# Two transformer blocks on one core: token halves around three norms, and a finer start

**Trace summary.** How to read it: one execution, slowest core, us unless ns; L and a number is a source line. 1 busy time by engine, 2 the same in 40 slices (tenths; PEclk the granted TensorE clock), 3 DMA queues, 4 the chain that set the end, 5 groups by cost and what they waited for, 6 DMA issues and landing times.

```text
span 2332.0 us, 29348 instructions
## 1 busy us (share of the span) xinstructions
PE 2263.9 (97%) x10344; PEld 1870.7 (80%) x10344; DVE 1520.1 (65%) x1971; ACT 1087.5 (47%) x1520; POOL 164.6 (7%) x178
## 2 busy tenths in 40 slices
PE   8999999999999999999989999989999999999997
PEld 6888787888888888888868887767888888888886
DVE  5445467767777777777766886767777544554555
ACT  5565354544434444334445775645443344434433
POOL 4000000000000000000000885000000000000000
PEclk9999999999999999999989999999999999999999
DMA  6656517778888888888856664666887666666653
GB/s 208 182 177 195 149 38 264 236 249 281 277 283 282 279 276 277 291 278 274 266 196 195 194 185 127 226 226 197 284 278 260 190 190 189 192 191 193 190 180 135
DMA packets 274071, 511.79 MB, mean 219 GB/s; under 512 B 20023, under 2 KB 28389, under 8 KB 273692
## 3 DMA queue, kind: packets, MB, share of 16 engines
q1 hardware_dynamic: 273948, 510.20, 69.1%
HBM read 508.04 MB, written 2.10 MB: 219 GB/s over the span
## 4 chain that ended last, share of the span: by engine, by line
PE 91%; DVE 4%; DMA 2%; ACT 2%; issue 2%; SPq 0%; DVEq 0%; ACTq 0%
PE bank L921 29%; PE bank L923 28%; PE bank L922 28%; DMA raw<-in_w_out 1%; DVE w_lo L1666 1%; PE bank L879 1%; PE bank L1019 1%; PE bank L952 1%; PE bank L939 1%; ACT w_hi L1282 1%; PE bank L893 1%; DMA raw<-in_w_in 0%; ACT ysb L1094 0%; DVE ada_acc L1643 0%; PE bank L828 0%
## 5 line engine op out<-in xcount | busy, mean ns | idle before, releaser
L1666 DVE TENSOR_TENSOR w_lo<-raw,w_hi 128x1024 fp32r<-128x1024 f32 x760 | 935.9, 1235 | 604.3 <-ACT w_hi L1282 594.7
L1282 ACT ACTIVATE w_hi<-raw 128x1024 fp32r<-128x1024 f32 x760 | 802.3, 1059 | 978.8 <-PE bank L923 918.8
L921 PE MATMUL bank<-w_hi,act_hi 128*128 128x512 f32 x2080 | 820.3, 394 | 9.0 <-DVE w_lo L1666 4.8
L923 PE MATMUL bank<-w_hi,act_lo 128*128 128x512 f32 x2080 | 812.6, 391 | 0.0
L922 PE MATMUL bank<-w_lo,act_hi 128*128 128x512 f32 x2080 | 812.2, 390 | 0.0
L921 PEld LDWEIGHTS bank<-w_hi,act_hi 128*128 128x128 f32 x2080 | 392.3, 189 | 91.9 <-issue 11.7
L923 PEld LDWEIGHTS bank<-w_hi,act_lo 128*128 128x128 f32 x2080 | 392.0, 188 | 82.8
L922 PEld LDWEIGHTS bank<-w_lo,act_hi 128*128 128x128 f32 x2080 | 392.5, 189 | 80.2 <-issue 0.7
L921 PE MATMUL bank<-w_hi,mid_hi 128*128 128x512 f32 x960 | 378.8, 395 | 7.3 <-DVE w_lo L1666 4.0
L923 PE MATMUL bank<-w_hi,mid_lo 128*128 128x512 f32 x960 | 374.5, 390 | 0.0
L922 PE MATMUL bank<-w_lo,mid_hi 128*128 128x512 f32 x960 | 374.5, 390 | 0.0
(11 more groups left out here) (246 smaller groups left out, 928.7 us busy)
## 6 DMA issues: line engine op xcount, KB each, us to landing
ada_raw<-in_ada_w SPq DMA_DIRECT2D x192, 512.0 KB, 5.2
raw<-in_w_gate SPq DMA_DIRECT2D x176, 512.0 KB, 4.0
raw<-in_w_up SPq DMA_DIRECT2D x176, 512.0 KB, 4.3
raw<-in_w_down SPq DMA_DIRECT2D x176, 512.0 KB, 4.4
raw<-in_w_in SPq DMA_DIRECT2D x168, 512.0 KB, 3.7
raw<-in_w_out SPq DMA_DIRECT2D x64, 512.0 KB, 5.5
x_res<-in_x SPq DMA_DIRECT2D x8, 256.0 KB, 7.7
raw<-in_cmp_w_k SPq DMA_DIRECT2D x4, 512.0 KB, 4.1
```

The lines of the kernel that those rows point to most:

```text
L921: pe.matmul(A_[t][:, :], h_, w_hi[:, s, kk, :], start=(k == 0), stop=False)
L923: ins = pe.matmul(A_[t][:, :], l_, w_hi[:, s, kk, :], start=False, stop=(k == KPU * nu - 1))
L1282: act.activation(w_hi[:, U % SPLIT_SLOTS].rearrange("p k n -> p (k n)"), raw[:, R % RAW_SLOTS].rearrange("p k n -> p (k n)"), ACT.Copy).th ...
L1666: dve.tensor_tensor(w_lo[:, U % SPLIT_SLOTS].rearrange("p k n -> p (k n)"), raw[:, R % RAW_SLOTS].rearrange("p k n -> p (k n)"), w_hi[:, U ...
```

**Timings so far.**

| what | measured |
|---|---|
| median of three runs | 2333.78 us (2332.36 to 2335.38) |
| profiled execution | 2333.73 us, span 2332.0 us |
| TensorE busy | 2263.9 us (97%) |
| VectorE busy, ScalarE busy | 1520.1 us (65%), 1087.5 us (47%) |
| 0 to 50 us | TensorE busy 39.37 us, granted clock 0.97 |
| 1180 to 1230 us (norm 2) | TensorE busy 40.86 us, granted clock 0.86 |
| 2280 to 2332 us (the end) | TensorE busy 38.81 us, granted clock 0.89 |
| pitch of the 512-column matmuls in the chain | 0.23 us, and 0.43 us in the stretch behind a pause |
| SyncE, 18.87 to 24.40 us | issues the small parameter loads one behind the other |
| chain before 34.80 us | 9.65 us of a load of raw from in_w_in |

**Reference program.**

```python
# first block
h = _rms_norm(x, attn_norm)
x = x + _hybrid_mixer(h, w_in, ...)          # ends in @ w_out
h = _rms_norm(x, ffn_norm)
x = x + (silu(h @ w_gate) * (h @ w_up)) @ w_down          # FFN1
# second block; sh*, sc*, g* are slices of silu(c) @ ada_w + ada_b
h = rms_norm(x, mix_pre_g) * (1.0 + sc1) + sh1            # norm 2, feeds w_in_2 (IN2)
y = hybrid_mixer(h, w_in_2, ..., w_out_2)                 # ends in OUT2
x = x + g1 * rms_norm(y, mix_post_g)                      # norm 3
h = rms_norm(x, ffn_pre_g) * (1.0 + sc2) + sh2            # norm 4, feeds FFN2
y = (silu(h @ w_gate_2) * (h @ w_up_2)) @ w_down_2        # FFN2
x = x + g2 * rms_norm(y, ffn_post_g)                      # norm 5, the output
```

**Change tried.** For the last chunks of FFN1, OUT2 and FFN2 the last four units are run for token tile 0, all four, and then for token tile 1. The first four units of IN2 and FFN2 are run in the same way. Every token tile has its own sum, root and reciprocal, so the work of tile 0 can start when its accumulator is complete. Rows are scaled, transposed and split in groups of four column tiles of one token tile. In every unit of every chunk the two products with w_hi now come first, behind a wait for w_hi alone, and the product with w_lo comes last. The final result is scaled and stored in other pieces. At the beginning x comes in a first piece of 256 columns, the parameter loads are issued three behind each of six weight units, and ScalarE's queue issues the loads of w_small. The diff is cut to its core.

```diff
+    TAILS = (S_FFN1[-1], S_OUT2[-1], S_FFN2[-1])
+    HEADS = (S_IN2[0], S_FFN2[0])
+    GROUPS = [(0, 0), (0, 1), (1, 0), (1, 1), (0, 2), (1, 2), (0, 3), (1, 3)]
...
+        X_CUTS = [0, 256] + list(range(CW, D + 1, CW))
+        x_loaded = [sem(f"x_loaded{i}") for i in range(len(X_CUTS) - 1)]
...
-            for q in range(D // CW):
+            for i, (n0, n1) in enumerate(zip(X_CUTS, X_CUTS[1:])):
                 for t in range(TT):
-                    sp.dma_start(x_res[:, t, q * CW:(q + 1) * CW],
-                                 io["x"][0, t * P:(t + 1) * P, q * CW:(q + 1) * CW]).then_inc(x_loaded[q], 16)
-                for u in (2 * q, 2 * q + 1):
-                    if u < RAW_SLOTS:
-                        sp.dma_start(raw[:, u], W["w_in"][:, KPU * u:KPU * u + KPU, 0:CW]).then_inc(raw_loaded[u], 16)
-            def load_params():
-                for src, r0, k in ROWS0[1:]:
-                    sp.dma_start(rows0[r0:r0 + k, :], src).then_inc(params_loaded, 16)
-                sp.dma_start(rows1[0:CMP_BLOCK, :], io["cmp_pos_k"][0]).then_inc(params_loaded, 16)
-                sp.dma_start(rows1[CMP_BLOCK:, :], io["cmp_pos_v"][0]).then_inc(params_loaded, 16)
-                sp.dma_start(conv_rows[:, :], io["conv_w_2"][0]).then_inc(params_loaded, 16)
-                sp.dma_start(forget_bias[:, :], io["fox_forget_bias"][0].partition_broadcast(P)).then_inc(
-                    params_loaded, 16)
+                    sp.dma_start(x_res[:, t, n0:n1],
+                                 io["x"][0, t * P:(t + 1) * P, n0:n1]).then_inc(x_loaded[i], 16)
+                if i < RAW_SLOTS:
+                    sp.dma_start(raw[:, i], W["w_in"][:, KPU * i:KPU * i + KPU, 0:CW]).then_inc(raw_loaded[i], 16)
+            params = [(rows0[r0:r0 + k, :], src) for src, r0, k in ROWS0[1:]]
...
+            def load_params(i):
+                for dst, src in params[3 * i:3 * i + 3]:
+                    sp.dma_start(dst, src).then_inc(params_loaded, 16)
...
-                    if c is S_IN1[0] and u == 6:
-                        load_params()
-                    if c is S_IN1[1] and u == 1:
-                        sp.dma_start(w_small[:, :, 0:FOX_H], W["w_in"][:, :, o_ff:o_ff + FOX_H]).then_inc(small_loaded, 16)
-                        sp.dma_start(w_small[:, :, FOX_H:N_SMALL], W["w_in"][:, :, o_gt:o_gt + 3 * NSA_H]).then_inc(
-                            small_loaded, 16)
+                    if R < RAW_SLOTS + 6:
+                        load_params(R - RAW_SLOTS)
...
-            for t in range(TT):
-                for h in range(2):
-                    sp.wait_ge(x_updated, 4 * (TT + t) + 2 * h + 2)
-                    sp.dma_start(out[0, t * P:(t + 1) * P, h * D // 2:(h + 1) * D // 2],
-                                 x_res[:, t, h * D // 2:(h + 1) * D // 2]).then_inc(out_stored, 16)
-            sp.wait_ge(out_stored, 16 * 2 * TT)
+            for h in range(2):
+                sp.wait_ge(x_out, h + 1)
+                sp.dma_start(out[0, 0:P, h * D // 2:(h + 1) * D // 2],
+                             x_res[:, 0, h * D // 2:(h + 1) * D // 2]).then_inc(out_stored, 16)
+            for n, (c0, c1) in enumerate(((0, 1024), (1024, 1536), (1536, D))):
+                sp.wait_ge(x_out, 3 + n)
+                sp.dma_start(out[0, P:T, c0:c1], x_res[:, 1, c0:c1]).then_inc(out_stored, 16)
...
-            def first_gemm(c, n):
-                turn_rows(n * NU)
-                turn_rows(n * NU + 1)
...
+            def tail_after(n, t, k):
+                if n == 2 and t == 1 and k == 2:
+                    turn_rows(2, 0)
+            def head_gemm(c, n):
+                if n == 3:
+                    turn_rows(n, 0)
+                turn_rows(n, 1)
+                def before(u, t=None):
+                    for tt in ([t] if t is not None else range(TT)):
+                        pe.wait_ge(act_lo_done, n * NU + GROUPS.index((tt, u // 2)) + 1)
+                def half_after(u, t):
+                    if t == 0 and u >= 2:
+                        turn_rows(n, u)
+                    if t == 1:
+                        turn_rows(n, u + 4)
+                gemm(c, None, before, half_after=half_after)
...
+            def products(c, r, u, tiles):
                 hi, lo = (act_hi, act_lo) if c["st"] == "act" else (mid_hi, mid_lo)
+                A_, nu, U = acc(c["C"]), c["nu"], c["U"] + u
+                s = U % SPLIT_SLOTS
+                pe.wait_ge(hi_done, at(U + 1, r, 2 * nu))
+                for kk in range(KPU):
+                    k = KPU * u + kk
+                    for t in tiles:
+                        h_, l_ = hi[:, k, t * P:(t + 1) * P], lo[:, k, t * P:(t + 1) * P]
+                        pe.matmul(A_[t][:, :], h_, w_hi[:, s, kk, :], start=(k == 0), stop=False)
+                        pe.matmul(A_[t][:, :], l_, w_hi[:, s, kk, :], start=False, stop=False)
+                pe.wait_ge(lo_done, at(U + 1, r, 2 * nu))
+                for kk in range(KPU):
+                    k = KPU * u + kk
+                    for t in tiles:
+                        ins = pe.matmul(A_[t][:, :], hi[:, k, t * P:(t + 1) * P], w_lo[:, s, kk, :], start=False,
+                                        stop=(k == KPU * nu - 1))
+                return ins
+            def by_token_tile(c, units, before, half_after):
+                a = c["ada"]
+                for t in range(TT):
+                    for k, u in enumerate(units):
+                        before(u, t)
+                        ins = products(c, None, u, [t])
+                        if t == 1:
+                            ins.then_inc(parts_used, 1)
+                        elif c in TAILS and k == len(units) - 1:
+                            ins.then_inc(half_done, 1)
+                        half_after(u, t)
+                        if c in TAILS and a and t == 0 and k == (2 if c["nu"] == NU else 3):
+                            ada_sum(a, None)
+                        if c in TAILS:
+                            tail_after(2 + TAILS.index(c), t, k)
...
+            def gemm(c, r, before=lambda u, t=None: None, after=lambda u: None, half_after=lambda u, t: None):
                 C, nu = c["C"], c["nu"]
-                A_ = acc(C)
                 for u in range(nu):
                     if u == 0:
                         if C >= 2:
                             wait_read(pe, C - 2, r)
+                    if c in HEADS and u < SPLIT_SLOTS:
+                        if u == 0:
+                            by_token_tile(c, range(SPLIT_SLOTS), before, half_after)
+                        continue
+                    if c in TAILS and u >= nu - SPLIT_SLOTS:
+                        if u == nu - SPLIT_SLOTS:
+                            by_token_tile(c, range(u, nu), before, half_after)
+                        continue
...
-                    U = c["U"] + u
-                    pe.wait_ge(lo_done, at(U + 1, r, 2 * nu))
-                    s = U % SPLIT_SLOTS
-                    for kk in range(KPU):
-                        k = KPU * u + kk
-                        for t in range(TT):
-                            h_, l_ = hi[:, k, t * P:(t + 1) * P], lo[:, k, t * P:(t + 1) * P]
-                            pe.matmul(A_[t][:, :], h_, w_hi[:, s, kk, :], start=(k == 0), stop=False)
-                            pe.matmul(A_[t][:, :], h_, w_lo[:, s, kk, :], start=False, stop=False)
-                            ins = pe.matmul(A_[t][:, :], l_, w_hi[:, s, kk, :], start=False,
-                                            stop=(k == KPU * nu - 1))
-                    ins.then_inc(parts_used, 1)
+                    products(c, r, u, range(TT)).then_inc(parts_used, 1)
...
+                unused = ysb[:, 0, :] if i < 2 else MISC[1][:, :]
+                act.activation(unused, src, ACT.Square, accum_out=sq_sum[:, i, t, q:q + 1]).then_inc(ss_act, 1)
+                act.wait_ge(ss_act, SQ_AT[i, t, q])
...
+            def head_split(c, n, prev, C):
+                last_square(prev, C, 0)
+                root_of(n, 0)
+                if n == 3:
+                    split(c, None, units=[0])
+                    new_squares(0)
+                    root_of(4, 0)
+                rows(n, 0)
+                if n == 2:
+                    split(c, None, units=[0])
+                    rows(n, 1)
+                    group_hi(n, 0)
+                    split(c, None, units=[1])
+                    last_square(prev, C, 1)
+                    root_of(n, 1)
+                    split(c, None, units=[2])
+                    group_hi(n, 1)
+                else:
+                    split(c, None, units=[1])
+                    last_square(prev, C, 1)
+                    rows(n, 1)
+                    root_of(n, 1)
+                    group_hi(n, 0)
+                    split(c, None, units=[2])
+                    group_hi(n, 1)
+                    new_squares(1)
+                    root_of(4, 1)
+                split(c, None, units=[3])
```

(228 more changed lines are left out.)

157 lines of the change are left out of this document (49 added, 108 removed).

**Outcome.** Run time went up by 0.51%.

The changed kernel took 2345.16 us (median of 6 runs, 2342.80 to 2346.68) against 2333.43 us before: ratio 1.0051, 95% interval 1.0041 to 1.0061. It is 11.7 us slower, where 2313.8 us had been forecast. The profiled execution took 2346.68 us, its span is 2345.0 us.

What follows compares the result with a forecast made beforehand. TensorE, busy 97% of the span, was taken to bound the kernel, so only its pauses and the lower clock behind them could be won. Gains 7 + 3 + 4 + 6 = 20 us gave 2313.8 us, range 2304 to 2323 us.

Steps and rivals of the forecast that it cites:

- Step 1: Norms 3 and 4: much of the first half's chain hides behind the second half's products, up to 5.5 us; gain 7 us.
- Step 2: Norm 2: 5.1 us wait behind additions, 5.5 us could hide, up to 2.7 us returns through late weights; gain 3 us.
- Step 3: The end: one addition of two, half of the 5.39 us of scaling and a little store leave the path; gain 4 us.
- Step 4: The beginning: spread parameter loads remove the 2.5 us w_lo wait and low clock, smaller first x piece helps; gain 6 us.
- Step 5: Every unit: running w_hi products first shortens the other w_lo waits a little, nearly all already counted; no separate gain.
- The strongest rival: Three tails, two heads: half passes starve for weights, about 5 us five times, leaving 2339 us; chance of slower 0.02.

**Why the prediction was wrong.**

**The main cause.** The first large products behind the norms (heads: the first chunks of IN2 and FFN2, eight units each) ran slower by more than the pauses ahead of them were shortened. Running the norms by token half took the gap in TensorE's products from 10.25 to 2.05 us at norm 2 and from 15.66 to 7.39 us at norms 3 and 4, and stretched the heads from 27 us to 41.5 and 43.8 us. There ScalarE and VectorE make the activations and the split weights. Counted from TensorE's last product ahead of the norm, their last piece of activations was ready after 36.3 us (before 34.4) at norm 2 and after 44.0 us (before 39.6) at norms 3 and 4. VectorE was busy for about the same time in these stretches, 27.0 and 31.3 us against 26.2 and 32.0: the work that had stood in the gap now stands in the head, and VectorE waits more. In the last units the programs hand each piece to and fro (weights, scale-and-shift, activations, weights), 4.15 us a unit where it had been 3.21. Behind the last piece TensorE then had two units to run where it had had one, 7.2 us against 3.0, because a piece now holds four column tiles of one token half.

With the three norms put back as before and the rest of the change kept, the kernel took 2323.2 us against 2345.2. With the norms still in halves, the order alone (weights split ahead and between the activations) gave back 7.3 us, and 9.3 us with its second step; one scale-and-shift in place of four, with three quarters of the scales and shifts left out, gave back 11.4 us alone and 22.4 us with the order, 2322.7 us. So the pace of ScalarE and VectorE sets the time of the heads. Of the 22 us that the halved norms cost, 7.5 us lie ahead of that, at the end of FFN1. What the coarser pieces cost, some 4.3 us a head by the traces, no run took back by itself.

**Step 1, the gain at norms 3 and 4 of 7 us: wrong.** What the prediction said of the gap was right in kind and size: it shrank by 8.3 us. The step that failed is the sentence that the second half's chain, with weight splits between its steps, "may make TensorE wait again", which had no price of its own in the 7 us. It cost 16.9 us, and the stretch lost 8.6 us in all. The prediction added up the chain up to the first product and took what follows as TensorE's. In the kernel before, VectorE had 1.22 + 0.68 + 0.35 + 1.00 = 3.25 us of work in a unit of 3.21 us, so it had nothing to spare. In the last units 0.36 us more of scale-and-shift and 0.96 us of waits for ScalarE, with the 0.35 us of row scaling gone from them, come to about the 4.15 us; in the first ones the second half's additions and sums come on top, with one piece 8.6 us behind the other.

**Step 2, norm 2, a gain of 3 us: wrong for the same reason, and by one more term.** It lost 10.6 us. Gap and head together took 43.6 us where they had taken 37.3. The rest, 4.4 us, is the half pass at the end of FFN1, which had been put at up to 2.7 us: TensorE waited 3.1 us there in one piece, then went at the lower of its two clock levels, 0.43 us a product against 0.23. The prediction called these weights late, with waits of up to 2.5 us; the 2.5 us is a wait at the beginning, and the one here was 2.0 us. Nor was it their transfer. The weights that TensorE waited for had landed at 1190.5 us, and ScalarE rounded them at 1194.3, because its program first waits for an addition and takes two squares:

```profile
1192.79 0.60 ACT L1156 ACTIVATE bank<-x_res 128x512 f32<-128x512 f32 x1 [2.49 <-DVE x_res L1785]
...
1194.30 2.00 ACT L1411 ACTIVATE w_hi<-raw 128x1024 fp32r<-128x1024 f32 x2
...
1195.41 0.79 PE L947 MATMUL bank<-w_hi,mid_hi 128*128 128x512 f32 x1 [3.07 <-ACT w_hi L1411]
```

**Step 3, the end, a gain of 4 us: right.** It is 4.5 us in the trace, from one addition and half of the scaling, as said.

**Step 4, the beginning, a gain of 6 us: wrong.** It gave 0.8 us. The small parameter loads that were blamed for the late weights were spread out, and the weights were on time. But another load was the dear one, the second of the two of w_small (192 KB in rows of 96 bytes). Its issue had held SyncE's queue for 7.83 us, and it now holds ScalarE's. The timeline of the changed kernel:

```profile
27.70 6.48 ACTq L1267 DMA_DIRECT2D w_small<-in_w_in  x1
...
34.23 0.84 ACT L1260 ACTIVATE act_hi<-bank,norm_scale 128x256 fp32r<-128x256 f32 x2 [5.34 <-issue]
```

ScalarE stands still for 5.3 us, and TensorE waits 3.2 us for the activations, where it had waited 2.4 us for weights, with the low clock behind it as before. In the profiled execution of the kernel with its norms as before, the same issue took 2.86 us, TensorE had no such pause, and it was 6.9 us ahead there: about what had been forecast, in one execution, the fastest of its six. In the six profiles with the long issue the kernel was 1.1 to 2.8 us ahead at the same matmul. In the Trainium skill, the page DMA: Bandwidth & Descriptors (Issuing engines are not separate DMA queues) says that issuing from several engines saves only the sequencer's time for the issue, which it calls usually small next to the transfer. Here that time was 6.48 us, and it was ScalarE's own work that stood behind it.

**Step 5, the products with w_hi first: perhaps undervalued.** The prediction had them as counted already. With the norms put back, TensorE waits 0.7 us where it had waited 2.0 us ahead of the last two units of FFN1, and the kernel gains 2.9 us around norm 2. No run has the new order alone.

**The strongest rival** in the prediction had the right side, slower, and 2339 us, but another mechanism: half passes that starve for weights. At the tail of FFN1 TensorE did wait for split weights, though for ScalarE's order and not for the load. For the heads, the larger part, it does not hold: with TensorE taking the heads unit by unit again and the rest unchanged, the kernel took 2346.4 us, as the changed one.

**What to carry to other kernels.**

Before a stage is begun earlier, add up what each engine has to do for every unit of that stage, and in what order it hands over: a shorter gap ahead of a stage is worth nothing if the feeding engines need longer than the matmuls behind it. Where two engines feed each other and a third, put one's next independent piece of work (here the split of the next weights) between its two steps that depend on the other; this order alone gave back 9 us of the 2345. Look also at how much work has to wait for the last piece: when that piece served two units and not one, 7.2 us of matmuls and waits stood behind it where 3.0 had. Before a load is moved to another engine's queue, read how long its issue holds that queue, and what the engine has due just then.

**What the runs showed of the hardware.**

VectorE's scale-and-shift out of the matmul banks took 0.402 us for 128x128, 0.540 us for 128x256 and 0.806 us for 128x512, that is about 1.05 ns a column and some 0.27 us for every instruction. For the same 512 columns, four instructions took 1.37 us in elapsed time, two 1.00 us and one 0.82 us. In the Trainium skill, VectorE: DVE Perf Modes (The TRN2 errata) says of operations that read SBUF that each instruction pays a fixed extra cost, so that many small tiles pay it once per tile; these read the matmul banks (PSUM), and the traces show a fixed part there too. The measured slope agrees with that section's 0.96 GHz. Its row for a source in PSUM, 120 cycles and the columns, gives an estimate of 0.26 us for the 128x128 form; 0.402 us was measured for one, and 0.32 us from the start of one to the start of the next, and that decides.

The issue of the second w_small load on ScalarE took 6.4 to 6.7 us in six of the traces and 2.86 us in one. The first, issued just ahead of it with 64 KB in rows of 32 bytes, took 0.43 us in all of them. So short rows alone do not say how long an issue holds the queue; nothing was run to find out what does. Left open as well is how much of the 4.4 us that the half pass at the tail of FFN1 cost could be had back by another order of ScalarE's work or by halving fewer units there.
